# Eight of the w_ada loads move from the attention into steps 5 to 8, and GpSimd's small broadcasts are issued later

## The chip, the cores and the metric

One Trainium2 chip; the program runs on all 8 cores at once, and no core talks to another. The metric is the device time of the slowest core in microseconds, as the median of the timed runs. A profile is one execution, seen on the slowest core of that execution.

## What is computed

One layer of a streaming encoder on 512 tokens of width 2048, in float32. A vector c gives the modulation, six vectors of 2048, by one matrix-vector product with w_ada (2048 x 12288, 96 MB):

```
mod = silu(c) @ w_ada + b_ada               # shift, scale, gate for the mixer and for the channel mixer
h   = rms_norm(x, norm_mix_pre) * (1 + sc_m) + sh_m
y   = mixer(h)                              # one projection w_in, two groups of 8 heads x 128, one projection w_out
x   = x + ga_m * rms_norm(y, norm_mix_post)
h   = rms_norm(x, norm_ffn_pre) * (1 + sc_f) + sh_f
x   = x + ga_f * rms_norm(conv_ffn(h), norm_ffn_post)
```

In the mixer the first 8 heads do causal softmax attention with a cumulative forget gate; the other 8 do the gated DeltaNet: a short causal convolution, normalised q and k, and a chunked recurrence over a state of 128 x 128 per head, with a triangular solve in every chunk. fox_forget_bias, gdn_dt_bias and gdn_A_log are one number per head; fox_out_norm and gdn_out_norm are one row of 128 each.

## The kernel before

Every core works for its own 64 output tokens, plus the tokens ahead of them: it gets x shifted to the right in a window of 512, and the mask mask_b (tmask) tells which positions are real. Each core reads all weights itself. Weights are split in a high and a low part so that TensorE's float32r matmuls are exact enough: ScalarE casts the high part (hi, L1033 to L1038), VectorE subtracts for the low part (lo, L1500 to L1503), in pieces ("parts") of 128 x 1024, two per load of 1 MB; a ring of four such parts feeds the matmuls.

**Stages.** First comes x, its transposes and the first 32 loads of w_ada, which are four groups of eight (phase A, in four quarters). Then come some units of the projection, eight DeltaNet steps (two groups of four heads, four chunks of 128 tokens each; `step(n)` with n = 0 to 7, called steps 1 to 8 here), the attention of heads 0 to 3 and 4 to 7 (`attend(0)` and `attend(1)`), the output projection and the channel mixer.

**The modulation.** VectorE forms silu(c) @ w_ada itself: a load of 1 MB holds 256 rows of w_ada by 1024 columns, and VectorE adds it to an accumulator in two multiply-adds of 128 x 1024, the two halves of a load (`ada`, L1522 to L1546). Eight loads fill a group; TensorE then sums the accumulator over the partitions into nb (`ada_sums`, L592 to L604), and VectorE takes the sum (`ada_take`). The table ada_acc (L291) tells which tile each of the 12 groups accumulates in; a group waits at its first half for the sum of the group that used the tile before. The first four groups are needed for h, the other eight only after the attention, so their 64 loads are spread as background over steps 1 to 8 and the attention. ADA_BEHIND (L92) says how many go behind each unit's weight: entries 9 and 10 belong to step 1, 11 and 12 to step 2, up to 23 and 24 for step 8; 25 to 31 belong to the units of the attention.

**SP's list.** SP issues nearly all loads, in the order of MIX_LOADS (L108 to L121), and waits for each until its place is free. In steps 5 to 8 and in the attention a place is one of three slots, taken in turn (MIX_SLOT, L144 to L156: the slot whose last load lies furthest back). A w_ada load has been consumed after its second half, a weight after its second low part. In steps 5 to 8 each half of a step is one weight load of a unit of the attention's keys or values (w1, then w2) and the w_ada loads behind it (a1, a2, ... behind w1, b1, b2, ... behind w2).

**VectorE's weave.** In steps 5 to 8 a generator `background` (L1741 to L1761) yields single pieces in this order: the two low parts of w1, the halves of the a loads, the two low parts of w2, the halves of the b loads. The step takes fixed numbers of them between the links of its own chain: one ahead of the six levels of the triangular solve, then 2, 1, 2, 2, 1 and 3 behind levels 1 to 6 (`before, after`, L1763), two near the end. What remains is the rest; the next step runs it right behind the minimum of its decay difference (`for _ in rest`, L1768), ahead of the product with the decay D (L1775). After step 8 it runs ahead of the attention.

**ScalarE's order in a step.** In order: the two casts of w1, exp of the decay difference, two copies, then six levels with a copy of the transpose (L1188) and of the product (L1191) each; the casts of w2 stand behind levels 4 and 5 (l == 3 and l == 4), with an evacuation of keys or values behind the first (L1165). ScalarE executes in order, so a cast that waits for its load holds what is behind it.

**GpSimd at the start.** It issues nine small loads of rows, the mask, the five broadcasts of head vectors and norm rows over 128 partitions (L1425 to L1429), then two strided loads of gate columns of w_in, and subtracts the 16 low halves of h (L1438 to L1440). VectorE waits for the mask ahead of the first modulated block; VectorE, ScalarE and GpSimd wait for the five broadcasts (small_in) when the gate columns have been projected.

Of the kernel before, what the change touches and what calls it, by code (L numbers as in the profile page):

```python
# [21 lines left out]
P = 128  # L22
T = 512
# [6 lines left out]
NH = 8  # L30
HD = 128
# [57 lines left out]
N_FIRST = 4  # L89
N_ADA0 = 8 * N_FIRST  # L90

ADA_BEHIND = [0] * 9 + [2, 2] * 4 + [3, 3] * 4 + [4, 4, 4, 4, 3, 3, 2]  # L92
ADA_UPTO = [N_ADA0 + sum(ADA_BEHIND[:i + 1]) for i in range(32)]


def behind(i):

    return [("ada", n) for n in range(ADA_UPTO[i] - ADA_BEHIND[i], ADA_UPTO[i])]

# [105 lines left out]
def build(nc, I, consts, tmask, out):  # L205
# [5 lines left out]
    with ctx:  # L211
        def sb(name, cols, dt=F32, where=None):
            return (where or ctx).enter_context(nc.sbuf_tensor(name, [P, cols], dt))
# [6 lines left out]
        gain_rows = sb("gain_rows", 2 * HD)  # L220
# [31 lines left out]
        hb = sb("hb", 32, F32, mix)  # L252
# [35 lines left out]
        tok_t = gate_t[:, 512:1024]  # L288
        qn = [ada_two[:, T:2 * T], qn1[:, :]]
        one_, two_, gate_ = ada_one[:, :], ada_two[:, :], gate_t[:, :]  # L290
        ada_acc = [one_, gate_, one_, gate_, one_, one_, two_, one_, two_, one_, one_, one_]  # L291

        P_h = [w(k) for k in range(4)]
        PT_t = [w(4), w(5)]
# [8 lines left out]
        mask_b = wk[:, 1024:1536]  # L303
# [24 lines left out]
        S = {n: ctx.enter_context(nc.semaphore(n)) for n in names}  # L328
# [4 lines left out]
        def xs(tile, k, a=0, b=T):  # L333
            return tile[:, k * T + a:k * T + b]
# [129 lines left out]
        def up_count(p, val):  # L464

            return sum(2 * n for _, n in FBLK[:p]) + (FBLK[p][1] if val else 0)
# [940 lines left out]
        def _(pool):  # L1407
# [14 lines left out]
            for rows, col, src in vec_rows:  # L1422
                pool.dma_start(rows_in[rows:rows + src.shape[0], col:col + P], src)\
                    .then_inc(S["rows_in2"], 16)
            pool.dma_start(mask_b, tmask.to_broadcast([P, T])).then_inc(S["own_in"], 16)  # L1425
            for k, name in enumerate(("fox_forget_bias", "gdn_dt_bias", "gdn_A_log")):
                pool.dma_start(hb[:, k * NH:(k + 1) * NH], I[name].to_broadcast([P, NH])).then_inc(S["small_in"], 16)
            for k, name in enumerate(("fox_out_norm", "gdn_out_norm")):
                pool.dma_start(gain_rows[:, k * HD:(k + 1) * HD], I[name].to_broadcast([P, HD])).then_inc(S["small_in"], 16)  # L1429

            pool.wait_ge(S["x_scaled"], 1)
            nc.gpsimd.memset(fab_raw[:, KB * NFAB:FAB_W], 0.0).then_inc(S["fab_padded"], 1)
            f = fab_raw[:, 0:KB * NFAB].rearrange("p (k c) -> p k c", k=KB)
# [1 line left out]
                .then_inc(S["fab_in"], 16)  # L1435
            pool.dma_start(f[:, :, NH:NFAB], w_in[:, AB_COL0:AB_COL0 + 2 * NH].rearrange("(k p) c -> p k c", p=P))\
                .then_inc(S["fab_in"], 16)
            for k in range(KB):  # L1438
                pool.wait_ge(S["h_hi_done"], k + 1)
                TT(xs(x_lo, k), xs(xnT, k), xs(x_hi, k).bitcast(F32), ALU.subtract).then_inc(S["h_ready"], 1)  # L1440

            def chunk_rows(n):

                g, c = n // NCK, n % NCK
                pool.dma_start(heads(gcb[:, :]), rows_d[NH + GRP * g:NH + GRP * g + GRP, c * CK:(c + 1) * CK].unsqueeze(0)
                               .to_broadcast([P, GRP, CK])).then_inc(S["step_in"], 16)
# [48 lines left out]
        def _(v):  # L1495
# [26 lines left out]
            def ada(first, end):  # L1522

                nonlocal ada_steps
                for n in range(first, end):
                    at = MIX_AT["ada", n]
                    g = n // 8
                    total = ada_acc[g]
                    for kk in range(2):
                        k = n % 8 * 2 + kk  # L1530
                        if kk == 0:
                            v.wait_ge(*mix_landed(at))
                            if k == 0:
                                before = [m for m in range(g) if ada_acc[m] is ada_acc[g]]
                                if before:
                                    v.wait_ge(S["ada_sum_done"], before[-1] + 1)
                        if k:
                            v.wait_ge(S["ada_step"], ada_steps)
                        src = mix_place(at)[:, kk * 1024:(kk + 1) * 1024]
                        if k == 0:  # L1540
                            ins = TS(total, src, cond[:, k:k + 1], None, ALU.mult)
                        else:
                            ins = STT(total, src, cond[:, k:k + 1], total, ALU.mult, ALU.add)  # L1543
                        ins.then_inc(S["ada_step"], 1)
                        ada_steps += 1
                        yield  # L1546

            def ada_behind(i):
                return ada(ADA_UPTO[i] - ADA_BEHIND[i], ADA_UPTO[i])

# [613 lines left out]
```

## Time and profile before

| | us |
|---|---|
| median of the three timed runs | 1363.42 (1359.93 to 1367.52) |
| profiled execution, its own time | 1359.37 |
| span of its slowest core (core 1) | 1357.5 |
| spans of all cores | 1335.8 to 1357.5 |

| engine | busy, us | share of the span |
|---|---|---|
| TensorE, matmul | 1129.5 | 83% |
| VectorE | 1043.4 | 77% |
| ScalarE | 680.4 | 50% |
| GpSimd | 227.7 | 17% |

All times in rows are microseconds from the start of the slowest core's span, unless marked ns. PE is TensorE's matmul, DVE is VectorE, ACT is ScalarE, POOL is GpSimd, SPq is SP's queue, which issues DMAs. "x2" says that equal instructions that follow each other are one row. "[0.92 <-ACT work L1178]" says that the engine stood idle for 0.92 us before the row and that ScalarE's instruction of line 1178 released it. A share of busy time over the whole span mixes stages with different limits; the rows further down are therefore taken stage by stage.

### The profile page before, as it was taken

To read this page: it belongs to the slowest core of one execution; us is meant where nothing else is said; L and a number is where in the kernel's file an instruction comes from. 1 tells how busy PE (TensorE), PEld (TensorE's weight loads), DVE (VectorE), ACT (ScalarE), POOL (GpSimd) and SP (SyncE) were. 2 spreads that over 40 slices of the span, in tenths; PEclk is the share of its full clock that TensorE was granted. 3 is DMA by queue.
4 is the path that set the end of the run, shared out by engine and by line. 5 is a ranking of instruction groups with operands and counts; after the bars stand their busy time and mean duration, and the time that the engine had idled before them with its cause. 6 is when DMAs were issued, how large, how long until landed. Compare 5 with 4: busy or idle time off the path is not lost. (4 is left out here: it accounts for less than half of the span.)

```text
span 1357.5 us, 14611 instructions; the slowest of 8 cores (1335.8 to 1357.5 us)
## 1 busy us (share of the span) xinstructions
PE 1129.5 (83%) x5438; PEld 838.7 (62%) x5438; DVE 1043.4 (77%) x1323; ACT 680.4 (50%) x864; POOL 227.7 (17%) x154
## 2 busy tenths in 40 slices
PE   0467669798999888899888977896998989797976
PEld 0356557687777777787776766655555555555553
DVE  0678859867785765767847667587899998989897
ACT  4512236545536353422223123566776767676766
POOL 2011110031331213224201000000022212222210
PEclk9587779899999998899989888986998999999989
DMA  9898842836455465556468886689999999999992
GB/s 242 243 295 281 291 124 93 234 123 206 144 194 172 139 194 163 186 158 194 161 209 246 276 284 215 185 273 319 327 337 329 339 329 338 333 338 331 328 350 106
DMA packets 149254, 326.82 MB, mean 241 GB/s; under 512 B 6098, under 2 KB 61570, under 8 KB 142974
## 3 DMA queue, kind: packets, MB, share of 16 engines
q1 hardware_dynamic: 146560, 316.06, 71.4%
q0 software_dynamic: 2016, 5.60, 2.2%
q10 hardware_dynamic: 608, 4.23, 0.9%
q8 instruction: 43, 0.70, 0.2%
q14 instruction: 27, 0.22, 0.1%
HBM read 325.31 MB, written 0.56 MB: 240 GB/s over the span
## 5 line engine op out<-in xcount | busy, mean ns | idle before, releaser
L1038 ACT ACTIVATE w_hi<-raw 128x1024 fp32r<-128x1024 f32 x202 | 208.3, 1054 | 176.7 <-DMA raw<-w_in 123.7
L1503 DVE TENSOR_TENSOR w_lo<-raw,w_hi 128x1024 fp32r<-128x1024 f32 x194 | 247.1, 1291 | 44.6 <-ACT w_hi L1038 44.0
L1503 DVE TENSOR_TENSOR w_lo<-raw_ffn,w_hi 128x1024 fp32r<-128x1024 f32 x170 | 237.6, 1421 | 21.3 <-ACT w_hi L1038 20.3
L1038 ACT ACTIVATE w_hi<-raw_ffn 128x1024 fp32r<-128x1024 f32 x192 | 199.9, 1057 | 76.5 <-PE acc L996 28.2
L554 PE MATMUL acc<-x_hi,w_hi 128*128 128x512 f32 x416 | 175.2, 421 | 11.2 <-DVE w_lo L1503 9.6
L556 PE MATMUL acc<-x_lo,w_hi 128*128 128x512 f32 x416 | 175.1, 421 | 0.0
L558 PE MATMUL acc<-x_hi,w_lo 128*128 128x512 f32 x416 | 172.5, 415 | 0.0
L1543 DVE SCALAR_TENSOR_TENSOR ada_one<-raw,cond,ada_one 128x1024 f32<-128x1024 f32 x97 | 130.1, 1341 | 26.0 <-DMA raw<-w_ada 23.3
L1012 PE MATMUL G<-w_hi,hid 128*128 128x512 f32 x176 | 80.8, 459 | 27.9 <-DVE w_lo L1503 27.2
L1463 POOL TENSOR_TENSOR work<-work,cst 128x512 f32<-128x512 f32 x48 | 75.1, 1572 | 169.8 <-PE G L584 110.1
L554 PEld LDWEIGHTS acc<-x_hi,w_hi 128*128 128x128 f32 x416 | 82.6, 199 | 30.7 <-issue 13.5
L558 PEld LDWEIGHTS acc<-x_hi,w_lo 128*128 128x128 f32 x416 | 83.0, 199 | 15.4
L1491 POOL TENSOR_TENSOR w_lo<-raw_ffn,w_hi 128x1024 fp32r<-128x1024 f32 x22 | 55.7, 2531 | 218.4 <-ACT w_hi L1038 218.4
L556 PEld LDWEIGHTS acc<-x_lo,w_hi 128*128 128x128 f32 x416 | 82.9, 199 | 14.4 <-issue 0.5
L994 PE MATMUL acc<-w_hi,h_hi 128*66 128x512 f32 x176 | 71.4, 406 | 11.5 <-DVE w_lo L1503 8.8
L1013 PE MATMUL G<-w_lo,hid 128*128 128x512 f32 x176 | 75.5, 429 | 0.0
L1188 ACT ACTIVATE work<-G 128x512 f32<-128x512 f32 x40 | 23.8, 595 | 102.5 <-PE G L535 102.5
L584 PE MATMUL G<-work 128*128 128x128 f32 x432 | 60.9, 287 | 14.5 <-POOL work L1471 12.1
L1806 DVE TENSOR_TENSOR work<-work,G 128x256 f32<-128x256 f32 x40 | 16.8, 419 | 73.0 <-PE G L792 72.9
L995 PE MATMUL acc<-w_lo,h_hi 128*66 128x512 f32 x176 | 70.7, 402 | 0.0
L996 PE MATMUL acc<-w_hi,h_lo 128*66 128x512 f32 x176 | 70.3, 399 | 0.0
L1012 PEld LDWEIGHTS G<-w_hi,hid 128*128 128x128 f32 x176 | 36.9, 210 | 54.0 <-DVE w_lo L1503 43.5
(364 smaller groups left out, 2200.5 us busy)
## 6 DMA issues: line engine op xcount, KB each, us to landing
raw_ffn<-w_up SPq DMA_DIRECT2D x63, 1024.0 KB, 16.7
raw<-w_ada SPq DMA_DIRECT2D x62, 1024.0 KB, 6.4
raw<-w_in SPq DMA_DIRECT2D x49, 1024.0 KB, 6.6
raw_ffn<-w_down SPq DMA_DIRECT2D x33, 1024.0 KB, 16.1
raw<-w_up SPq DMA_DIRECT2D x25, 1024.0 KB, 14.3
kv<-w_ada SPq DMA_DIRECT2D x32, 512.0 KB, 10.9
raw<-w_out SPq DMA_DIRECT2D x16, 1024.0 KB, 7.0
raw<-w_ada SPq DMA_DIRECT2D x24, 512.0 KB, 11.8
```

The source lines that it names most:

```text
L554: mm(acc[u % 2][:, :], hi[:, c], xs(x_hi, k), start=k == 0, stop=False)
L556: mm(acc[u % 2][:, :], hi[:, c], xs(x_lo, k), start=False, stop=False)
L558: last = mm(acc[u % 2][:, :], lo[:, c], xs(x_hi, k), start=False, stop=k == KB - 1)
L994: mm(dst, xt(h2_hi, k), hi, start=k == 0, stop=False)
L995: mm(dst, xt(h2_hi, k), lo, start=False, stop=False)
L996: last = mm(dst, xt(h2_lo, k), hi, start=False, stop=k == KB - 1)
L1012: mm(G[q][:, :], lhs, part_at(w_hi, part)[:, c], start=p == 0 and kk == 0, stop=False)
L1013: last = mm(G[q][:, :], lhs, part_at(w_lo, part)[:, c], start=False, stop=p == NB - 1 and kk == 4 * n - 1)
L1038: A(part_at(w_hi, part), src_of(part), ACT.Copy).then_inc(S["hi_ready"], 1)
L1463: TT(heads(Upb[l % 2]), heads(Up_t), over_heads(cs(C_MU + P * (l + 1))), ALU.mult).then_inc(S["upb_ready"], 1)
L1503: TT(part_at(w_lo, part), src_of(part), part_at(w_hi, part).bitcast(F32), ALU.subtract)\
L1543: ins = STT(total, src, cond[:, k:k + 1], total, ALU.mult, ALU.add)
```

## The change

Two edits are independent of each other.

In the first, entries 17 to 24 of ADA_BEHIND go from 3 to 4, entries 25 to 31 go from 4, 4, 4, 4, 3, 3, 2 to 3, 3, 2, 2, 2, 2, 2. Steps 5 to 8 so take 32 loads instead of 24, the attention 16 instead of 24. SP's list, VectorE's weave and the places at which TensorE sums a finished group follow from the same table; the fixed counts of the weave stay. The eleventh group gets the tile ada_two in place of ada_one.

In the second, GpSimd issues the mask behind the two strided loads of gate columns, and the five broadcasts behind its last low half of h.

```diff
--- before.py
+++ after.py
@@ -89,7 +89,7 @@
 N_FIRST = 4
 N_ADA0 = 8 * N_FIRST
 
-ADA_BEHIND = [0] * 9 + [2, 2] * 4 + [3, 3] * 4 + [4, 4, 4, 4, 3, 3, 2]
+ADA_BEHIND = [0] * 9 + [2, 2] * 4 + [4, 4] * 4 + [3, 3] + [2] * 5
 ADA_UPTO = [N_ADA0 + sum(ADA_BEHIND[:i + 1]) for i in range(32)]
 
 
@@ -288,7 +288,7 @@
         tok_t = gate_t[:, 512:1024]
         qn = [ada_two[:, T:2 * T], qn1[:, :]]
         one_, two_, gate_ = ada_one[:, :], ada_two[:, :], gate_t[:, :]
-        ada_acc = [one_, gate_, one_, gate_, one_, one_, two_, one_, two_, one_, one_, one_]
+        ada_acc = [one_, gate_, one_, gate_, one_, one_, two_, one_, two_, one_, two_, one_]
 
         P_h = [w(k) for k in range(4)]
         PT_t = [w(4), w(5)]
@@ -1422,12 +1422,6 @@
             for rows, col, src in vec_rows:
                 pool.dma_start(rows_in[rows:rows + src.shape[0], col:col + P], src)\
                     .then_inc(S["rows_in2"], 16)
-            pool.dma_start(mask_b, tmask.to_broadcast([P, T])).then_inc(S["own_in"], 16)
-            for k, name in enumerate(("fox_forget_bias", "gdn_dt_bias", "gdn_A_log")):
-                pool.dma_start(hb[:, k * NH:(k + 1) * NH], I[name].to_broadcast([P, NH])).then_inc(S["small_in"], 16)
-            for k, name in enumerate(("fox_out_norm", "gdn_out_norm")):
-                pool.dma_start(gain_rows[:, k * HD:(k + 1) * HD], I[name].to_broadcast([P, HD])).then_inc(S["small_in"], 16)
-
             pool.wait_ge(S["x_scaled"], 1)
             nc.gpsimd.memset(fab_raw[:, KB * NFAB:FAB_W], 0.0).then_inc(S["fab_padded"], 1)
             f = fab_raw[:, 0:KB * NFAB].rearrange("p (k c) -> p k c", k=KB)
@@ -1435,9 +1429,14 @@
                 .then_inc(S["fab_in"], 16)
             pool.dma_start(f[:, :, NH:NFAB], w_in[:, AB_COL0:AB_COL0 + 2 * NH].rearrange("(k p) c -> p k c", p=P))\
                 .then_inc(S["fab_in"], 16)
+            pool.dma_start(mask_b, tmask.to_broadcast([P, T])).then_inc(S["own_in"], 16)
             for k in range(KB):
                 pool.wait_ge(S["h_hi_done"], k + 1)
                 TT(xs(x_lo, k), xs(xnT, k), xs(x_hi, k).bitcast(F32), ALU.subtract).then_inc(S["h_ready"], 1)
+            for k, name in enumerate(("fox_forget_bias", "gdn_dt_bias", "gdn_A_log")):
+                pool.dma_start(hb[:, k * NH:(k + 1) * NH], I[name].to_broadcast([P, NH])).then_inc(S["small_in"], 16)
+            for k, name in enumerate(("fox_out_norm", "gdn_out_norm")):
+                pool.dma_start(gain_rows[:, k * HD:(k + 1) * HD], I[name].to_broadcast([P, HD])).then_inc(S["small_in"], 16)
 
             def chunk_rows(n):
```

## Rows read from the trace of the kernel before

**Rows 1.** Busy time by stage: stretch, length, engines, granted clock, DMA share, GB/s.
```profile
568.00:614.00 46.00, 43.49 (x276) 37.16 (x275) 32.28 (x36) 12.95 (x20) 14.02 (x10) 0.99 0.59 187
...
742.00:759.50 17.50, 15.24 (x64) 12.10 (x64) 13.17 (x15) 3.09 (x4) 0.00 (x0) 0.80 0.91 286
...
759.50:779.00 19.50, 17.20 (x81) 14.36 (x80) 12.93 (x16) 3.09 (x4) 0.00 (x0) 0.82 0.87 280
```

**Rows 2.** Timeline of VectorE, steps 5, 6: start, us, operation, [idle before, releaser].
```profile
560.32 2.59 DVE L1543 SCALAR_TENSOR_TENSOR ada_two<-raw,cond,ada_two 128x1024 f32<-128x1024 f32 x2
...
570.09 2.59 DVE L1543 SCALAR_TENSOR_TENSOR ada_two<-raw,cond,ada_two 128x1024 f32<-128x1024 f32 x2
...
574.21 0.69 DVE L1775 TENSOR_TENSOR work<-work 128x512 f32<-128x512 f32 x1 [0.92 <-ACT work L1178]
...
587.81 1.28 DVE L1543 SCALAR_TENSOR_TENSOR ada_two<-raw,cond,ada_two 128x1024 f32<-128x1024 f32 x1
...
592.36 2.60 DVE L1543 SCALAR_TENSOR_TENSOR ada_two<-raw,cond,ada_two 128x1024 f32<-128x1024 f32 x2
```

**Rows 3.** Timeline of SP's queue, the two weights of step 6.
```profile
562.94 0.37 SPq L498 DMA_DIRECT2D raw<-w_in  x1
...
589.12 0.37 SPq L498 DMA_DIRECT2D raw<-w_in  x1
```

**Rows 4.** Timeline of ScalarE in step 6.
```profile
571.58 2.01 ACT L1038 ACTIVATE w_hi<-raw 128x1024 fp32r<-128x1024 f32 x2 [11.70 <-DMA raw<-w_in]
...
595.96 1.06 ACT L1038 ACTIVATE w_hi<-raw 128x1024 fp32r<-128x1024 f32 x1 [0.79 <-DMA raw<-w_in]
...
598.23 0.60 ACT L1188 ACTIVATE work<-G 128x512 f32<-128x512 f32 x1 [0.72 <-PE G L535]
```

**Rows 5.** Timeline of VectorE, start of steps 7 and 8.
```profile
615.81 2.59 DVE L1543 SCALAR_TENSOR_TENSOR ada_one<-raw,cond,ada_one 128x1024 f32<-128x1024 f32 x2
...
620.87 0.69 DVE L1775 TENSOR_TENSOR work<-work 128x512 f32<-128x512 f32 x1 [1.87 <-ACT work L1178]
...
662.01 2.60 DVE L1543 SCALAR_TENSOR_TENSOR ada_two<-raw,cond,ada_two 128x1024 f32<-128x1024 f32 x2
...
665.53 0.69 DVE L1775 TENSOR_TENSOR work<-work 128x512 f32<-128x512 f32 x1 [0.32 <-ACT work L1178]
```

**Rows 6.** The line that loads weights, L498: time from issue to landing.
```profile
DMA to landing us min/median/max: 4.7/6.8/17.7
```

**Rows 7.** Timeline of TensorE and VectorE: level 6 of step 6, a sum.
```profile
606.52 1.05 PE L584 MATMUL G<-work 128*128 128x128 f32 x8
...
609.33 0.69 DVE L1830 TENSOR_TENSOR work<-G,sct 128x512 f32<-128x512 f32 x1
...
678.60 1.84 PE L602 MATMUL nb<-cst,ada_one 128*128 128x1 f32 x16
```

**Rows 8.** Busy time at the start: slowest core twice, then core 5.
```profile
20.00:30.00 10.00, 0.09 (x1) 0.00 (x0) 0.00 (x0) 5.71 (x7) 0.00 (x0) 1.00 0.94 125
...
30.00:40.00 10.00, 3.96 (x19) 3.33 (x20) 4.14 (x4) 7.64 (x8) 2.79 (x3) 1.00 1.03 310
...
20.00:30.00 10.00, 1.04 (x5) 0.63 (x3) 1.44 (x2) 5.76 (x7) 0.00 (x0) 1.00 1.02 344
```

**Rows 9.** DMA queues between 20 and 30 us: packets, MB, share of 16 engines.
```profile
q0 software_dynamic: 129, 0.14, 56.9%
```

**Rows 10.** DMA issues: KB, us from issue to landing.
```profile
gain_rows<-gdn_out_norm POOLq DMA_DIRECT2D x1, 64.0 KB, 22.6
```

**Rows 11.** Timeline of VectorE, first modulation sum: slowest core, then core 5.
```profile
69.44 0.17 DVE L1518 TENSOR_TENSOR mod<-nb,vec 128x8 f32<-128x8 f32 x1 [3.16 <-PE nb L602]
...
60.65 0.17 DVE L1518 TENSOR_TENSOR mod<-nb,vec 128x8 f32<-128x8 f32 x1 [1.77 <-PE nb L602]
```

**Rows 12.** Timeline: GpSimd's last low half of h; VectorE's first read of hb.
```profile
186.68 5.13 POOL L1440 TENSOR_TENSOR x_lo<-xnT,x_hi 128x512 fp32r<-128x512 f32 x3 [1.29 <-ACT x_hi L1081]
...
217.29 0.22 DVE L1675 TENSOR_TENSOR work<-work,hb 128x64 f32<-128x64 f32 x1
```

## The prediction

> **What bounds the kernel now.** I read the views in this order: spans of the cores, busy time by stage, then, for the stages that the diff touches, the timeline of each engine. The chain of waits that ended last is of little use here: it reaches back only into the channel mixer, which the diff leaves alone.
>
> Three stages are touched, with three different limits. Steps 5 to 8 (the second group of DeltaNet heads) are a serial chain: in step 6 TensorE is busy 43.5 of 46.0 us, but with projection matmuls threaded between the links, and VectorE is busy only 32.3 [rows 1]. What ends last there is a hand-over from one engine to the next, level after level. The attention is limited by its loads: the DMA engines are busy at 0.91 and 0.87 while five loads of 1 MB arrive per head [rows 1]. The start is limited by the first eight w_ada loads, whose last link is the first modulation sum.
>
> **Where the loads stand in the steps.** From step 5 on SP's list is served through three slots in turn, so a load goes out when the load three places before it has been consumed. The old list repeats: weight w1, loads a1 to a3, weight w2, loads b1 to b3, next w1. So w2 goes out when a1 is consumed and the next w1 when b1 is. The rows show both: VectorE ends a1 at 587.81 + 1.28 = 589.09 and SP issues a weight at 589.12; it ends b1 at 560.32 + 2.59 = 562.91 and SP issues one at 562.94 [rows 2, 3]. Neither weight has cover: ScalarE stands idle for w1 (11.70 us until 571.58) and for w2 (0.79 until 595.96) [rows 4], and both casts stand in ScalarE's queue ahead of work of the chain.
>
> With four loads in each half, w2 stands three places behind a2 and the next w1 behind b2. VectorE's weave keeps its counts (lo, lo+a1, a1, a2, a3, then one and three pieces in levels 5 and 6, two at the end, the rest after the next step's difference). a2 is consumed one level later than a1; b1 moves from level 6 to the end of the step, and b2, b3, b4 fall into the rest.
>
> **Price at the boundary of steps.** Step 6: b2 becomes the first pair of the rest, which ends at 570.09 + 2.59 = 572.68 [rows 2]; w1 goes out then, 9.74 later than at 562.94. A weight takes 6.8 us to land in the median, 4.7 at the shortest [rows 6]; here it took 8.64 beside two other loads. The product with D began at 574.21, released by ScalarE, 2.63 behind the landing (two casts, the exponential) [rows 2, 4]. New: 572.68 + 6.8 + 2.63 = 582.1, or 7.9 later. Four more halves in the rest, 5.1 us of VectorE, are over by then. Steps 7 and 8 in the same way [rows 5]: the pair ends at 618.41 and 664.61, the products start at 627.8 and 674.0 instead of 620.87 and 665.53: 7.0 and 8.5. Together 23.4. With 4.7 for a landing it is 17, with 8.64 it is 29. Behind ScalarE's wait stand exp(D) and the evacuations of keys and values; TensorE and GpSimd wait for these.
>
> **Price in the levels.** a2 ends at 592.36 + 2.60 = 594.96, so w2 goes out 5.84 later and lands at about 601.8 [rows 2, 3]. Behind its cast and one evacuation ScalarE was free at 598.23 - 0.72 = 597.51 and copied the transpose of level 5 at 598.23 [rows 4]. New: 601.80 + 1.55 = 603.35, or 5.1 later. All four steps have this place: 20.5. Bounds: 12 with 4.7 for the landing, 28 if a landing is as slow as 8.64.
>
> **Smaller terms.** w2's first low half now follows a4's second half in level 6, and TensorE meets it four projection matmuls before the product that makes v: VectorE finishes it two pieces (1.28 us a half of a load, a low half about the same) after it frees that level, so the product that ran from 606.52 to 607.57 ends near 610.3; VectorE took it at 609.33 anyway [rows 7]. About 1 us, four times: 4, between 0 and 8. Sums of finished groups: three now fall behind level 2 of a step instead of one, 1.84 us of TensorE each [rows 7], partly beside ScalarE's copies: 1.5 each, 3 in all, between 0 and 4. The new accumulator for the eleventh group takes away one wait in the attention and adds none: its earlier user, the ninth group, is summed in step 8. I take that as 0 to -2, inside the attention's term.
>
> Steps: 23.4 + 20.5 + 4 + 3 = +51, bounds 29 to 69.
>
> **The attention.** Eight of its 1 MB loads go. Five loads per head take 17.5 and 19.5 us [rows 1], so one is worth 3.7 where the loads are the limit: 29.6 at most. But TensorE is busy 15.2 and 17.2 us of these stretches at a granted clock of 0.80 and 0.82 [rows 1], some 12.2 to 14.1 at full clock, so a head with three loads (11 us of DMA) will not go below about 14. Summed over the units: 3.7 before the first head, 2.9, 5.5, 4.5 in the next three, 2 and 2 after these: 20. Against it stands the entry: six halves of rest instead of two ahead of the first logits (5.1 us), and the ninth unit's weight later by the same rule, which ScalarE meets ahead of the first exponentials: +4. Net -16, bounds -26 and -4.
>
> **The start.** Between 20 and 30 us the slowest core gets 125 GB/s, in the next 10 us 310 [rows 8]: the queue of GpSimd, where only the five broadcasts are left, holds 56.9% of the engines' time and moves 0.14 MB [rows 9]. The last of the five lands 22.6 us after its issue [rows 10]. Without them this stretch would carry 310 - 125 = 185 GB/s x 10 us = 1.85 MB more, which is 6 us of arrival. Core 5 happens to get 344 GB/s in that stretch [rows 8] and its first sum is taken at 60.65 instead of 69.44 [rows 11]. The mask (256 KB) now crosses during the loads, about 0.8 us, but leaves the time in which x arrives. I take -7, bounds -9 and -2. The following quarters each begin with the sum of the one before, so this shifts everything behind it.
>
> At their new place the broadcasts are free. GpSimd's last low half ends at 186.68 + 5.13 = 191.81, five issues follow, and its next instruction waits for the stored rows anyway. The first reader starts at 217.29 [rows 12]; 25.5 us lie between, against 22.6 for the slowest of the five in the crowd of the start. If the reader waits, or the broadcasts hold up the one weight of that stretch, it costs up to 3.
>
> **The sum.** -7 + 51 - 16 = +28 on the profiled execution's 1359.4: 1387.4. The median of the three timed runs is 4.0 above that execution, so I predict 1391.
>
> **Rivals.**
> 1. *A weight lands in the shortest time.* At the three boundaries only one load is in flight beside it. With 4.7 instead of 6.8 [rows 6] the seven waits lose 2.1 each: 1391 - 15 = 1376. For it: it goes out behind fewer loads. Against: w2 took 6.84 in step 6 with almost nothing beside it [rows 3, 4]. The Trainium skill (DMA: Bandwidth & Descriptors, section "Anatomy of one DMA — SWDGE (gpsimd) path") fits a DMA's time as 2.0 us plus its bytes at 436 GB/s. For 1 MB that is an estimate of 4.4 us, by which the sum would be 17 lower, 1374; the median in the trace is 6.8, and I go by the trace.
> 2. *The waits lie beside the path: faster.* If something else in a step ends as late as ScalarE, the late weights cost nothing; only the smaller terms (7) stay, and the loads of the attention are worth their full 29.6 less 4: 1363 - 7 + 7 - 26 = 1337. It decides at the product with D: another releaser than ScalarE there would have to be within 8 us. Against: at 574.21 VectorE itself idled 0.92 for ScalarE, which idled 11.70 for the weight [rows 2, 4].
> 3. *Gain and loss cancel.* Only the boundaries cost (17 to 23), the levels' wait being taken up by TensorE's projection matmuls, and start and attention give their best: about 1363 - 9 - 26 + 30 = 1358 to 1364. Against: the transpose of level 5 waited 0.72 us, no more [rows 4].
> 4. *The waits cost more than their length.* In stretches where weights come late the granted clock is 0.80 and 0.82, in step 6 it is 0.99 [rows 1]. If seven waits each bring 2 us of slower matmuls, and the attention gives only 8: 1391 + 14 + 8 = 1413.
>
> **How the numbers follow.** Forecast 0.55 (its own range 1378 to 1404), rival 1 0.12, rival 4 0.13, rival 2 0.13, rival 3 0.07. Half a per cent, about what a measurement can tell here, is 6.8 us: the forecast, rivals 1 and 4 are slower (0.80), rival 3 is no change (0.07), rival 2 faster (0.13). The range 1366 to 1410 leaves out rival 2, most of rival 3 and the end of rival 4.
>
> **What would show it.** Right: in steps 6 to 8 the product with D 7 to 8 us later behind the difference than now, with ScalarE idle for w_in until then; about 5 more between levels 4 and 5; heads of about 14 us in the attention; the first modulation sum near 62 us. Wrong: SP issuing weights in the steps as early as before; no idle time of ScalarE for w_in in the levels; the stretch from 20 to 30 us still slow, which would mean that the broadcasts were not its cause.

## The result, and the profile after

The changed kernel takes 1403.28 us in the median of five runs (1398.67 to 1421.16), beside 1367.52 for the kernel before in the same session: 1.0295 times as long, 95% interval 1.0267 to 1.0323, some 40 us. (Executions in which one die was slowed down are left out of every ratio, so a ratio is not quite the quotient of the medians.) The forecast was 1391, the range 1366 to 1410, slower with 0.80. The profiled execution took 1398.67, 39.3 more than the one before; its slowest core is core 7 with 1396.6.

Where the 39 us lie is read by cutting every core's timeline at four events: VectorE's difference that opens step 5, its last subtraction of the triangular solve in step 8, the load of the own rows of x that closes the attention, and the end. Means of the eight cores in one execution each, us (the last five kernels are explained below):

| stretch | before | after | gp_only | w2_ahead | weave | weave_w1_late | weave_no_att |
|---|---|---|---|---|---|---|---|
| start to step 5 | 506.7 | 505.9 | 504.1 | 503.8 | 505.4 | 505.4 | 504.5 |
| steps 5 to 8 | 186.4 | 247.5 | 186.2 | 220.8 | 198.2 | 218.6 | 198.6 |
| attention | 171.0 | 150.2 | 172.3 | 150.5 | 145.5 | 145.3 | 131.4 |
| rest | 483.6 | 485.2 | 485.1 | 485.0 | 484.3 | 485.0 | 484.7 |
| span | 1347.8 | 1388.8 | 1347.8 | 1360.1 | 1333.4 | 1354.3 | 1319.1 |

So the steps lost 61 us, the attention won 21, and the start won almost nothing.

Steps first. VectorE's timeline of step 6 in the changed kernel (start, us, operation, [idle before, releaser]) answers to [rows 2]:

```profile
576.40 0.69 DVE L1765 TENSOR_TENSOR work<-gcb,sct 128x512 f32<-128x512 f32 x1
...
578.19 8.01 DVE L1542 SCALAR_TENSOR_TENSOR ada_two<-raw,cond,ada_two 128x1024 f32<-128x1024 f32 x6
586.12 0.68 DVE L1772 TENSOR_TENSOR work<-G,work 128x512 f32<-128x512 f32 x1
591.04 0.69 DVE L1774 TENSOR_TENSOR work<-work 128x512 f32<-128x512 f32 x1 [4.24 <-ACT work L1178]
...
611.18 2.60 DVE L1542 SCALAR_TENSOR_TENSOR ada_one<-raw,cond,ada_one 128x1024 f32<-128x1024 f32 x2
...
623.61 0.42 DVE L1805 TENSOR_TENSOR work<-work,G 128x256 f32<-128x256 f32 x1 [5.30 <-PE G L792]
```

The rest now has six pieces instead of two, and even behind them the product with D waits 4.24 us more for ScalarE's exponential. Next the two weights of this step, in SP's queue [rows 3] and at ScalarE [rows 4]:

```profile
580.81 0.37 SPq L498 DMA_DIRECT2D raw<-w_in  x1
...
613.81 0.37 SPq L498 DMA_DIRECT2D raw<-w_in  x1
```

```profile
588.42 2.00 ACT L1038 ACTIVATE w_hi<-raw 128x1024 fp32r<-128x1024 f32 x2 [20.67 <-DMA raw<-w_in]
...
619.51 1.06 ACT L1038 ACTIVATE w_hi<-raw 128x1024 fp32r<-128x1024 f32 x1 [5.53 <-DMA raw<-w_in]
...
620.95 0.59 ACT L1188 ACTIVATE work<-G 128x512 f32<-128x512 f32 x1
```

Both issues stand within 0.1 us of the end of the load three places ahead: a third of the row of six, the pair b2, ends at about 580.86 and w1 goes out at 580.81; a2 ends at 613.78 and w2 goes out at 613.81. ScalarE's idle time for w1 went from 11.70 to 20.67, for w2 from 0.79 to 5.53. Over steps 5 to 8 the eight weights took this long from issue to landing [rows 6]:

```profile
DMA to landing us min/median/max: 5.7/7.4/8.6
```

Links of the chain, us, from VectorE's timelines of the slowest cores (before | after):

| step | difference to product with D | level 4 to 5 | level 5 to 6 | level 6 to next difference |
|---|---|---|---|---|
| 5 | 10.42, 11.07 | 7.06, 14.49 | 5.25, 6.16 | 9.45, 9.68 |
| 6 | 5.91, 14.64 | 4.54, 8.23 | 4.22, 5.49 | 8.68, 10.53 |
| 7 | 6.85, 13.28 | 4.54, 8.42 | 4.23, 5.28 | 8.81, 10.71 |
| 8 | 5.31, 14.83 | 4.55, 10.60 | 4.21, 5.42 | |

Busy time of step 6 and of the first three intervals between heads of the changed kernel (columns as in [rows 1]: stretch, length, TensorE, its weight loads, VectorE, ScalarE, GpSimd, granted clock, DMA share, GB/s):

```profile
576.40:639.60 63.20, 47.65 (x274) 40.21 (x273) 37.88 (x40) 12.72 (x20) 13.97 (x10) 0.89 0.54 171
805.70:822.50 16.80, 13.82 (x57) 11.09 (x57) 10.83 (x14) 3.09 (x4) 0.00 (x0) 0.80 0.84 274
822.50:833.40 10.90, 10.79 (x57) 8.93 (x56) 8.02 (x10) 2.79 (x4) 0.00 (x0) 1.00 0.78 264
833.40:847.70 14.30, 14.30 (x81) 12.26 (x80) 7.66 (x10) 3.15 (x5) 0.00 (x0) 1.00 0.87 275
```

A head takes 11 to 17 us where it took 17.7 to 19.5, and from the second one on TensorE is busy nearly all the time at a granted clock of 1.00, the upper of its two levels throughout, instead of 0.80. In step 6 TensorE does the same matmuls (274 recorded, 276 before) in 63 instead of 46 us.

At the start the changed kernel does show what was forecast for the stretch from 20 to 30 us [rows 8], and loses it behind:

```profile
20.00:30.00 10.00, 1.06 (x5) 0.66 (x4) 2.04 (x2) 8.60 (x10) 0.00 (x0) 1.00 0.99 315
30.00:40.00 10.00, 5.25 (x25) 4.21 (x26) 5.14 (x4) 7.07 (x9) 3.05 (x4) 0.95 1.04 284
40.00:50.00 10.00, 5.53 (x24) 4.33 (x23) 2.81 (x3) 7.22 (x9) 0.00 (x0) 0.50 0.97 242
```

The DMA queues of the changed kernel between 40 and 50 us (packets, MB, share of 16 engines), and then those of the kernel before:

```profile
q1 hardware_dynamic: 1102, 2.12, 70.4%
q0 software_dynamic: 103, 0.30, 26.5%
```

```profile
q1 hardware_dynamic: 1391, 2.68, 85.9%
q0 software_dynamic: 81, 0.17, 13.6%
```

And the first two modulation sums of the changed kernel on VectorE [rows 11]:

```profile
67.44 0.17 DVE L1517 TENSOR_TENSOR mod<-nb,vec 128x8 f32<-128x8 f32 x1 [3.16 <-PE nb L602]
...
108.61 0.17 DVE L1517 TENSOR_TENSOR mod<-nb,vec 128x8 f32<-128x8 f32 x1 [3.73 <-PE nb L602]
```

The stretch carries 315 GB/s instead of 125, and VectorE starts on the first load at 26.59 instead of 33.59, 7.0 earlier. The first sum is only 2.0 earlier than 69.44, the second 0.6 earlier than 109.16. Between 40 and 50 us GpSimd's queue, where the mask now follows the gate columns, holds 26.5% of the engines instead of 13.6%, and SP's queue has 70.4% instead of 85.9%. VectorE's rows of the third and the fifth w_ada load, in the kernel before and then in the changed one, show where the lead goes:

```profile
44.67 2.60 DVE L1543 SCALAR_TENSOR_TENSOR ada_one<-raw,cond,ada_one 128x1024 f32<-128x1024 f32 x2 [4.20 <-DMA raw<-w_ada]
...
51.35 2.60 DVE L1543 SCALAR_TENSOR_TENSOR ada_one<-raw_early,cond,ada_one 128x1024 f32<-128x1024 f32 x2 [1.12 <-DMA raw_early<-w_ada]
```

```profile
36.37 2.61 DVE L1542 SCALAR_TENSOR_TENSOR ada_one<-raw,cond,ada_one 128x1024 f32<-128x1024 f32 x2 [3.21 <-DMA raw<-w_ada]
...
49.75 2.60 DVE L1542 SCALAR_TENSOR_TENSOR ada_one<-raw_early,cond,ada_one 128x1024 f32<-128x1024 f32 x2 [4.62 <-DMA raw_early<-w_ada]
```

The lead is 8.3 us at the third load and 1.6 at the fifth.

### The profile page after: what moved, and what is told of

It is laid out like the page before. It is cut to its first block and busy times, and to the rows that moved or that the text cites. A ratio compares the mean times of both kernels' runs of the same rounds, so it can differ in the third digit from the quotient of the medians.

```text
span 1396.6 us, 14611 instructions; the slowest of 8 cores (1380.0 to 1396.6 us)
## 1 busy us (share of the span) xinstructions
PE 1132.9 (81%) x5438; PEld 840.0 (60%) x5438; DVE 1043.8 (75%) x1323; ACT 680.4 (49%) x864; POOL 226.2 (16%) x154
## 3 DMA queue, kind: packets, MB, share of 16 engines
q10 hardware_dynamic: 608, 4.23, 0.9%
## 5 line engine op out<-in xcount | busy, mean ns | idle before, releaser
L1502 DVE TENSOR_TENSOR w_lo<-raw,w_hi 128x1024 fp32r<-128x1024 f32 x194 | 243.8, 1276 | 54.1 <-ACT w_hi L1038 53.7
L1542 DVE SCALAR_TENSOR_TENSOR ada_one<-raw,cond,ada_one 128x1024 f32<-128x1024 f32 x82 | 110.8, 1351 | 8.2 <-DMA raw<-w_ada 5.8
L1805 DVE TENSOR_TENSOR work<-work,G 128x256 f32<-128x256 f32 x40 | 16.8, 420 | 95.6 <-PE G L792 95.5
## 6 DMA issues: line engine op xcount, KB each, us to landing
raw_ffn<-w_down SPq DMA_DIRECT2D x33, 1024.0 KB, 16.6
raw<-w_up SPq DMA_DIRECT2D x25, 1024.0 KB, 14.8
```

The lines of the kernel that those rows point to most:

```text
L1502: TT(part_at(w_lo, part), src_of(part), part_at(w_hi, part).bitcast(F32), ALU.subtract)\
```

## The experiments

**The two edits apart.** gp_only is the kernel before with GpSimd's edit alone; five_late moves the five broadcasts but leaves the mask at its old place; loads_only has the table and the accumulator alone. The edit of five_late against gp_only:

```diff
+            pool.dma_start(mask_b, tmask.to_broadcast([P, T])).then_inc(S["own_in"], 16)
             pool.wait_ge(S["x_scaled"], 1)
...
-            pool.dma_start(mask_b, tmask.to_broadcast([P, T])).then_inc(S["own_in"], 16)
             for k in range(KB):
```

Expected of gp_only: 

> GpSimd's edit alone, the loads spread as before. In the changed kernel the first load was consumed 7.0 us earlier than before (26.59 against 33.59), but the first sum was taken only 2.0 earlier and the second 0.6 earlier. Theory A (the lead is lost on the way, whatever is done in the steps): within 2 us of the kernel before, about 1362, first sum near 67, second near 108. Theory B, my forecast (the start is worth 7, and something else in the changed kernel ate it): about 1356.

Expected of five_late: 

> As gp_only, but the mask stays at its old place, ahead of the five broadcasts' old place; only the five are issued late. Theory A1 (the mask, which in the changed kernel crosses among the loads between 35 and 50 us, eats the lead): the queue of GpSimd holds about 15% of the engines between 40 and 50 us instead of 26.5, the first sum comes at 62 to 64, and the time is 3 to 5 us below gp_only. Theory A2 (the lead is lost because the loads of the second quarter arrive no sooner): the first sum may be earlier, the second sum is taken at 107 to 109 as in gp_only, and the time is within 2 us of gp_only.

Expected of loads_only: 

> The eight loads moved as in the changed kernel, GpSimd's issues left as before. If the two edits add up, this stands 4.6 us (what gp_only gave) above the changed kernel: 1.033 times the kernel before, some 45 us. If the start's gain is lost again once the steps are slow, it is as slow as the changed kernel, 1.0295. If my forecast of 7 for the start holds: 1.0345.

Measured: gp_only 1356.49 us, 0.9966 of before (0.9953 to 0.9979), 4.6 us less; five_late 1357.1, 0.9985 (0.9967 to 1.0004); loads_only 1401.52, 1.0282 (1.0228 to 1.0335). In the means of eight cores VectorE starts on the first load at 32.3, 26.1 and 27.0 us (before, gp_only, five_late), the first sum is taken at 67.5, 64.9 and 63.0, the second at 105.8, 103.8 and 102.3. VectorE's fifth load and first sum on the slowest core of five_late:

```profile
45.81 2.61 DVE L1542 SCALAR_TENSOR_TENSOR ada_one<-raw_early,cond,ada_one 128x1024 f32<-128x1024 f32 x2 [1.40 <-DMA raw_early<-w_ada]
...
62.75 0.17 DVE L1517 TENSOR_TENSOR mod<-nb,vec 128x8 f32<-128x8 f32 x1 [3.16 <-PE nb L602]
```

gp_only has the time of theory B, but on its slowest core the sums of theory A (67.33 and 107.65). The mask among the loads costs 1.8 us of the first sum in the means, as A1 says, but the time of five_late is no better than gp_only's, against A1 and as A2 has it. A2's second sum at 107 to 109 did not occur either: on the slowest core of five_late it is taken at 103.42. loads_only alone carries the whole slowdown; its interval is too wide to tell whether the start's 4.6 would come on top, and it leaves out the 7 of the forecast (1.0345).

**The late w2.** One exchange in SP's list of the changed kernel:

```diff
+for _i in range(2, 10, 2):
+    _p = MIX_LOADS.index(("w", W_START[U_FOX] + _i))
+    MIX_LOADS[_p - 1:_p + 1] = MIX_LOADS[_p], MIX_LOADS[_p - 1]
```

> The changed kernel with one exchange in SP's list: each w2 of steps 5 to 8 stands ahead of the half's last load, so that it goes out when a1 is consumed, as before the change. Nothing else moves. Theory L (the steps lengthened because weights land late): the 21 us between levels 4 and 5 go, ScalarE no longer idles for w2, the gaps to the next step stay as in the changed kernel: 1403 - 21 = 1382. Theory V (the eight loads cost by their volume, in VectorE's time and in DMA, wherever the weights stand): 1400 to 1406, with the time reappearing elsewhere in the step.

Measured: 1374.49 us, 1.010 (1.007 to 1.0129), 27 to 29 below the changed kernel. ScalarE and VectorE in step 6 of this kernel:

```profile
601.13 1.06 ACT L1041 ACTIVATE w_hi<-raw 128x1024 fp32r<-128x1024 f32 x1 [0.93 <-DMA raw<-w_in]
```

```profile
577.26 0.69 DVE L1777 TENSOR_TENSOR work<-work 128x512 f32<-128x512 f32 x1 [6.20 <-ACT work L1181]
...
606.13 0.42 DVE L1808 TENSOR_TENSOR work<-work,G 128x256 f32<-128x256 f32 x1 [1.60 <-PE G L795]
```

From level 4 to level 5 it is 4.54 us again in steps 6 to 8, and from 5 to 6 it is 4.23; the boundary keeps its wait for ScalarE (16.6, 14.6 and 14.8 us from the difference to the product). With the same loads in the same steps, theory V is out for this part. The gain is above the 21 expected in part because the time from level 5 to 6 came back too, 4.0 us over the four steps: w2's low half is met earlier.

**Both weights early.** Other counts of the weave, which consume a2 a level earlier and b2 ahead of the next difference:

```diff
-                before, after = ((2, 1), (4, 3, 3, 4, 5, 1)) if g == 0 else ((0, 1), (2, 1, 2, 2, 1, 3))
+                before, after = ((2, 1), (4, 3, 3, 4, 5, 1)) if g == 0 else ((0, 1), (3, 2, 2, 2, 2, 3))
```

> The changed kernel with other counts of pieces in steps 5 to 8: 3, 2, 2, 2, 2, 3 behind the six levels instead of 2, 1, 2, 2, 1, 3, so that a2 is consumed one level earlier and b2 ahead of the next step; SP's list is as in the changed kernel, and the rest has 3 pieces instead of 6. Theory L: w2 goes out about 1.3 us later than before the change instead of 5.8, w1 of the next step about 1.8 later instead of 10: the steps cost 10 to 16 us over those before instead of 58, and with the attention's 20 the time is 1353 to 1362. Theory V: VectorE has the same pieces and the DMA the same bytes, so 1398 to 1406.

Measured: 1344.05 us, 0.9882 (0.9864 to 0.99): 56 to 59 us below the changed kernel and 16 below the kernel before, 1.2% with an interval clear of 1. The steps cost 12 over before in the mean, as theory L has it; the attention wins 25.5 where 20 was put in, and the time is below the 1353 to 1362 that L gave. SP's queue and VectorE in step 6 of weave, and the product of step 7:

```profile
558.83 0.37 SPq L498 DMA_DIRECT2D raw<-w_in  x1
```

```profile
569.47 0.69 DVE L1774 TENSOR_TENSOR work<-work 128x512 f32<-128x512 f32 x1 [1.49 <-ACT work L1178]
...
597.64 0.42 DVE L1805 TENSOR_TENSOR work<-work,G 128x256 f32<-128x256 f32 x1 [1.71 <-PE G L792]
...
618.13 0.69 DVE L1774 TENSOR_TENSOR work<-work 128x512 f32<-128x512 f32 x1
```

w1 goes out 2.8 us ahead of the difference (561.62) instead of 4.4 behind it, and the product comes 7.85 and 6.40 us behind the difference, in step 7 without any wait.

**Rest or weight.** weave made the rest shorter and the weight earlier at once. weave_w1_late puts only the weight back:

```diff
+for _i in range(3, 9, 2):
+    _p = MIX_LOADS.index(("w", W_START[U_FOX] + _i))
+    MIX_LOADS[_p:_p + 2] = MIX_LOADS[_p + 1], MIX_LOADS[_p]
```

> weave with one exchange in SP's list at each of the three boundaries of steps 5 to 8: the next step's w1 stands behind the next step's first load, so that it goes out when b3 is consumed, in the rest, instead of b2. VectorE's order and its rest of 3 pieces stay. Theory L (the product with D waits for w1's landing): w1 goes out about 6.5 us later, the product with D falls from 6.4 to 7.9 behind the difference to 12.5 to 14.5, three times; 17 to 20 us above weave. Theory R (at the boundary it was the six pieces of rest that cost, the weight had cover): within 3 us of weave.

Measured: 1362.53 us, 1.003 (0.9997 to 1.0064), 18.5 to 20 above weave (20.4 in the steps of the table). w1 of step 6 goes out at 574.65, 3.1 us behind the difference. VectorE at the boundary to step 6, 13.28 us behind the difference at 571.56:

```profile
577.25 0.68 DVE L1775 TENSOR_TENSOR work<-G,work 128x512 f32<-128x512 f32 x1
584.84 0.69 DVE L1777 TENSOR_TENSOR work<-work 128x512 f32<-128x512 f32 x1 [6.91 <-ACT work L1181]
```

VectorE is through with the same short rest and idles 6.91 us for ScalarE. So theory L holds for the boundary as well: with this rest it is the landing that the product waits for, not VectorE's pieces.

**The floor of a head.** weave without the 16 w_ada loads that the attention still carries:

```diff
-ADA_BEHIND = [0] * 9 + [2, 2] * 4 + [4, 4] * 4 + [3, 3] + [2] * 5
+ADA_BEHIND = [0] * 9 + [2, 2] * 4 + [4, 4] * 4 + [0] * 7
...
```

Three further lines, left out here, take the missing groups out of the waits and form the channel mixer's gate from b_ada alone, so this kernel computes something else.

> weave with the 16 w_ada loads of the attention left out (the channel mixer's gate is then b_ada alone). Theory T (my forecast's: a head does not go much below what TensorE needs, which I put at 14 and weave showed to be 12 at most): heads of 12 us as in weave, and only the entry and the head with three loads get shorter: 5 to 9 us below weave. Theory D (also heads with two loads are still limited by the arrival of loads): heads of 8 to 10 us, 15 us or more below weave.

Measured: 1331.54 us, 0.978 (0.9729 to 0.9831), 12.5 to 14 below weave, between the two theories. Heads follow each other by 12.57 us three times (742.78, 755.35, 767.92, 780.49), with TensorE busy throughout and the DMA mostly free:

```profile
760.00:770.00 10.00, 10.00 (x54) 8.42 (x53) 1.52 (x4) 2.92 (x4) 0.00 (x0) 1.00 0.39 105
```

So theory T is right on the heads (weave's later ones, 12.3 and 12.6 us from weight to weight, have TensorE busy throughout), but too low on the rest of the stage: its 14 us come from the entry and the first heads, where ScalarE of weave still idles 10.46 and 6.99 us for the first two weights of keys and values.

**The start once more, on weave.** weave again; weave with GpSimd's old issues; weave with the mask early and the five late.

Expected of weave_again: 

> weave once more, as the base of the next two: 0.988 of the kernel before, about 1344.

Expected of weave_old_start: 

> weave with GpSimd's issues as before the change (mask and five broadcasts ahead of the loads). Theory S (the start's edit is worth what gp_only gave, whatever the steps do): 3 to 6 us above weave. Theory N (it is worth nothing outside the noise; changed kernel and loads_only did not differ either): within 2 us of weave.

Expected of weave_five: 

> weave with the mask at its old place, ahead of the loads, and the five broadcasts issued late. five_late had its first sums 1.8 us earlier than gp_only in the mean of the cores, but not a better time. Theory A1 (the mask among the loads costs): 2 us or more below weave. Theory A2 (the second quarter takes it back): within 1.5 us of weave.

Measured: 0.9891 (0.9874 to 0.9907), 0.9905 (0.9887 to 0.9922) and 0.9878 (0.9862 to 0.9895); 1348.2, 1348.75 and 1346.05 us. weave_old_start is 1.9 us above weave_again and weave_five 1.8 below it, and the intervals overlap: inconclusive, nearer to N and A2. gp_only gives the start's edit 2.9 to 6.4 us, weave_old_start against weave_again -1.4 to 5.2: it is worth a few us, below the 7 of the forecast.

## Why the prediction was right or wrong

The sign, the mechanism and the range held; the time is 12 us above the forecast, and the step on the start failed. By the terms of the sum, on the profiled executions:

| term | forecast (bounds) | measured |
|---|---|---|
| w1 at the boundaries of steps 6 to 8 | 23.4 (17 to 29) | 8.73 + 6.43 + 9.52 = 24.7 |
| w2 between levels 4 and 5, steps 5 to 8 | 20.5 (12 to 28) | 7.43 + 3.69 + 3.88 + 6.05 = 21.1 |
| w2's first low half, level 5 to the end of the step | 4 (0 to 8) | 4.4 + 4.0 = 8.4 |
| sums behind level 2 | 3 (0 to 4) | 2.2 |
| not named (product to level 1, opening of step 5) | 0 | 2.1 |
| steps 5 to 8 | 51 (29 to 69) | 58.4 |
| attention | -16 (-26 to -4) | 151.6 - 171.8 = -20.2 |
| start (these two executions; gp_only's runs gave -4.6) | -7 (-9 to -2) | -0.4 |
| rest | 0 | 1.3 |
| sum | 28 | 39 |

*The weights.* Right, and shown by taking each back alone: 27 us for w2 (with its low half), 18.5 to 20 for w1 from weave's side. The rule of the three slots gave the issue times to within 0.1 us. The landing took 7.4 in the median where 6.8 was put in. Rival 1's shortest landing of 4.7 did not occur. The estimate of 4.4 worked out from the Trainium skill (DMA: Bandwidth & Descriptors, "Anatomy of one DMA — SWDGE (gpsimd) path") does not agree with the eight landings of 5.7 to 8.6 here, and the measurement decides; the section fits DMAs on GpSimd's path, and these loads go out on SP's queue with others in flight. Rival 2 (waits beside the path) is refuted by w2_ahead and weave_w1_late, rival 3 (the levels' wait taken up by TensorE) by the 21.1 us between levels 4 and 5. Rival 4 would have made the waits dearer than their length: the granted clock of step 6 did fall from 0.99 to 0.89, but the links that hold neither a weight nor a sum grew by 2.1 us in all where rival 4 put 14, so that price was not paid.

*The smaller terms.* The low half of w2 is mis-sized: 8.4 instead of 4. Half of it was put between level 6 and the product that makes v, as forecast; the other half lies between levels 5 and 6, which the forecast took as free and which w2_ahead gives back.

*The attention.* The term is right within its bounds, its parts less so. The entry cost 5.7 us (from step 8's last subtraction to the first head, 41.1 to 46.8) where it was put at +4 less 3.7 for a load. Four intervals between heads gave 19.3 where 2.9, 5.5, 4.5 and 2 were put, 14.9 in all: 17.7, 19.3, 18.0 and 19.5 became 16.8, 11.0, 14.3 and 13.1. The first three together gave the 12.9 that was put for them, but by 0.9, 8.3 and 3.8, so that agreement is luck. The floor of 14 was too high: weave_no_att shows 12.57, and the 11.0 and 14.3 together are two of these. The remainder gave 6.6 instead of 2, and no run takes it apart. (The gains in the forecast add up to 20.6, where it writes 20.)

*The start.* The first sum was to come near 62 and came at 67.44, though the stretch from 20 to 30 us was as fast as foreseen. Two terms failed. One is "about 0.8 us" for the mask, its bytes at the rate of SP's queue. Between 40 and 50 us 0.30 MB on GpSimd's queue held 26.5% of the engines and 2.12 MB on SP's 70.4%, so a byte there took 2.7 times as much of them, and the mask's 0.26 MB come to an estimated 2.3 us of all engines. The Trainium skill (DMA: Bandwidth & Descriptors, "Queues, rings and completion order") says that each DMA engine serves its queues in turn, a packet from each; the trace shows the two queues sharing the engines in this stretch, not the order of their packets. In the changed kernel the lead falls from 8.3 to 1.6 us between the third and the fifth load, while gate columns and mask cross; five_late, with the mask early, still leads by 5.5 at the fifth and takes its first sum at 62.75, where the forecast had it. In the means the mask costs 1.8 us.

The other is "1.85 MB more, which is 6 us of arrival". The slowest core did get 1.9 MB more, but it was one of the worst in that stretch: the eight cores of the kernel before had 107 to 344 GB/s, 190 in the mean. So the mean lead at the first sum is 4.5 us even in five_late, and 1.9 in the changed kernel. "This shifts everything behind it" held in part. The mean lead at the first sum, 2.7 (gp_only), 4.5 (five_late) and 1.9 us (changed kernel), is 2.1, 3.5 and 0.5 at the second, with VectorE waiting for its loads and the DMA share at 0.93 to 1.01 on every core of gp_only from 70 to 100 us; from there to step 5 it shrinks no more (2.6, 4.0 and 0.8). Why five_late's larger lead does not show in the time stays open; its attention is 2.8 us longer in the mean than before, and no run here tells why. That the broadcasts are free at their new place was right: VectorE read hb at 216.47 without a wait.

## What to carry to other kernels

Where loads share slots in turn, adding a load to a group delays every load behind it by one consumption: count which one releases each load that a chain waits for, and keep that one where it was, by the order of the list or by when its predecessor is consumed. Here the same move of eight loads, with GpSimd's issues as before, is 38 us slower with the old weave (loads_only) and 13 us faster with a weave of one piece more in three levels (weave_old_start). A lead early in a stage that is limited by arrival is worth what its last load gains, not its first.

## What the runs showed of the hardware

A queue with little traffic can hold many DMA engines: 0.14 MB on GpSimd's queue took 56.9% of them for 10 us before the change, and with it gone the slowest core got 315 instead of 125 GB/s. How much it holds varies from core to core: on core 5 of the same execution 0.16 MB on that queue took 14.6%. Over the three kernels with the early broadcasts (before, loads_only, weave_old_start) the cores get 95 to 344 GB/s between 20 and 30 us, over the nine with the late ones 300 to 337. With loads arriving in time, the granted clock in the heads went from 0.80 to 1.00, as TensorE went from waiting between units (15.24 of 17.50 us busy) to being busy throughout; a head with as many matmuls (65 recorded, 64 before) then took 12.57 us, less than those 15.24.
